# Interleaving the prompt's and the sample's attentions in 36 gate slots, with the sample's heads in four column tiles

## The diff under test

Twelve gates stay as they are. The other 36 become slots of one unrolled list (`SLOT_N` = 36) on every engine. In each slot comes the gate, then pieces of all four attentions at once: the prompt's window heads in slots 0 to 7, the prompt's memory heads in slots 9 to 13, the sample's key units in slots 0 to 4 (batches 0 to 3) and 7 to 11 (batches 4 to 7), its value units in 14 to 22 and 23 to 33, the sample's memory keys in 16 to 23 and its values in 24 to 31, one batch each.

For the sample, head h of a batch goes to column tile 32h, with the 8 query columns alone as stationary and rows 32h to 32h+7 of PSUM as output; four successive matmuls thus go to four column tiles. Group 0 and memory read their queries straight from `hb`; for groups 1 and 2 a small zero-padded `z` (two batches deep) stays. The softmax of four batches is done at once on 128 partitions x 4 rows of columns, without the multiply by the reciprocal until the output. The staging copies `q_st`, `v_st`, `mq_st`, `mv_st` and the buffers `zm`, `z4` are gone, and heads are picked by constants.

```diff
-NORM_G, WIN_G, MEM_G, MEMS_G, WINS_G = 12, 2, 2, 6, 4
+NORM_G = 12
+SLOT_N = 3 * KT - NORM_G
+W_SLOT, M_SLOT, S_SCORED, S_TURN = 0, 9, (4, 11), (6, 13)
+KM_SLOT, N_TURN, N_BACK, S_BACK = 16, (20, 24), (28, 32), (23, 34)
+def spread_units():
+    for first, slots in ((0, 5), (7, 5), (14, 9), (23, 11)):
+        n = 4 * UNITS
...
@@ block.sync @@
+            for s in range(SLOT_N):
+                if KM_SLOT <= s < KM_SLOT + 2 * NB:
+                    load_memory(s - KM_SLOT)
+                for m in UNITS_AT[s]:
+                    load_unit(m)
+                for r in range(2):
+                    n = 2 * (NORM_G + s + 2) + r
+                    if n >= 2 * NORM_G + 4:
+                        load(gates, n, Place(GATE0 + n))
...
@@ block.scalar @@
+            for s in range(SLOT_N):
+                gate(NORM_G + s)
+                if s < 2 * HG and s % 2:
+                    window_copy(s // 2)
+                if M_SLOT < s <= M_SLOT + MH:
+                    memory_copy(s - M_SLOT - 1)
+                if s < 2 * HG and s % 2 == 0:
+                    window_exp(s // 2)
+                if M_SLOT <= s < M_SLOT + MH:
+                    memory_exp(s - M_SLOT)
+                if s in S_SCORED:
+                    sample_exp(S_SCORED.index(s))
+                if s in (KM_SLOT + 3, KM_SLOT + 7):
+                    sample_memory_exp((s - KM_SLOT) // 4)
...
@@ block.vector @@
+            for s in range(SLOT_N):
+                gate(NORM_G + s)
...
+                if s < 2 * HG and s % 2 == 0:
+                    window_softmax(s // 2)
+                if M_SLOT <= s < M_SLOT + MH:
+                    memory_softmax(s - M_SLOT)
+                if s in S_SCORED:
+                    sample_max(S_SCORED.index(s))
...
@@ block.tensor @@
+            def unit(m):
...
+                for h in range(HG):
+                    rows_of = slice(32 * h, 32 * h + NS)
...
+                        query = hb[:, h, own(b)] if u == 0 else z[:, n % 2, u - 1, h, :]
+                        last = pe.matmul(ps[rows_of, 5 + block_n // 4, block_n % 4 * P:(block_n % 4 + 1) * P], query,
+                                         kv_h, start=u == 0 or GROUP_OF[u - 1] != g,
+                                         stop=u == UNITS - 1 or GROUP_OF[u + 1] != g, tile_position=(0, 32 * h))
...
+            new_scores()
+            for s in range(SLOT_N):
+                gate(NORM_G + s)
+                if s < 2 * HG and s % 2:
+                    window_turn(s // 2)
+                if M_SLOT < s <= M_SLOT + MH:
+                    memory_turn(s - M_SLOT - 1)
+                if s in S_TURN:
+                    sample_turn(S_TURN.index(s))
...
+                for m in UNITS_AT[s]:
+                    unit(m)
+                if KM_SLOT <= s < KM_SLOT + 2 * NB:
+                    sample_memory(s - KM_SLOT)
+                if s < 2 * HG and s % 2:
+                    window_mix(s // 2)
+                if M_SLOT < s <= M_SLOT + MH:
+                    memory_mix(s - M_SLOT - 1)
+                if s < 2 * HG and s % 2 == 0:
+                    window_scores(s // 2)
+                if M_SLOT <= s < M_SLOT + MH:
+                    memory_scores(s - M_SLOT)
```

More of the change, by code:

```diff
@@ L411, in _ @@
             first_of_stage(gates, GATE0)
[L412 to L454, removed]
+            rest_of_stage(gates, GATE0, 2 * NORM_G + 4)
@@ L745, in _, with window_copy @@
                 e.then_inc(a_exped, 1)
[L746 removed]
+            def window_copy(h):
                 act.wait_ge(a_turned, h + 1)
[L748 to L753 removed]
+                act.copy(pT[:, 0:3 * P], ps[:, 2, 0:3 * P])
+                act.copy(pT[:, 3 * P:9 * P], ps[:, 3:5, 0:3 * P]).then_inc(a_copied, 1)
@@ L779, in _ @@
[L779 to L788 removed]
+                act.copy(pT[:, 512 * (h % 2):512 * (h % 2) + 2 * NP], ps[:, 3, :]).then_inc(m_copied, 1)
@@ new lines, in sample_copy, with sample_out @@
+            def sample_copy(i):
+                for b in range(4):
+                    dve.wait_ge(s_turned, 4 * i + b + 1)
+                    dve.tensor_copy(pTs[i][:, b], strided(ps[:, 5 + b % 3, :], 0, [[P, 4], [32, HG], [1, NS]])
+                                    ).then_inc(pt_copied, 1)
+            def sample_out(i):
+                TT(s_stat(i, 5), s_stat(i, 3), s_stat(i, 4), ALU.add)
+                dve.drain()
+                dve.reciprocal(s_stat(i, 6), s_stat(i, 5))
+                dve.drain()
+                dve.wait_ge(v_done, 4 * (i + 1))
+                if i:
+                    dve.wait_ge(s_back, i)
+                for b in range(4):
+                    last = TS(osb[:, b, :], ps[:, 5 + i, b * P:(b + 1) * P], s_stat(i, 6)[:, b:b + 1], None, ALU.mult)
+                last.then_inc(s_out, 1)
@@ L1622, in _ @@
             gate(11)
-            with pe.Fori(0, HG) as h:
-                pe.wait_ge(a_staged, h + 1)
-                for g in range(G):
-                    def keys(n):
-                        return hb[:, bass.ds(h + (g * 12 + HG), 1), 0:n].rearrange("p o n -> p (o n)")
-                    pe.matmul(ps[:, 2, g * P:(g + 1) * P], q_st[:, g, 0:P], keys(P), start=True, stop=True)
-                    last = pe.matmul(ps[:, 3 + g // 2, (g % 2) * NP:(g % 2 + 1) * NP], q_st[:, g, P:NP], keys(NP),
-                                     start=True, stop=True)
+            GROUP_OF = [g for g in range(G) for _ in range(min(DILATIONS[g], NS))]
@@ new lines, in new_scores @@
+            def new_scores():
+                pe.wait_ge(vt_copied, 4 * G)
+                for i in range(2):
+                    for b in range(4):
+                        for g in range(G):
+                            at = b * NEW + g * 32
+                            for h in range(HG):
+                                last = pe.matmul(ps[32 * h:32 * h + NS, 6 + i, at:at + 32],
+                                                 hb[:, g * 12 + h, own(4 * i + b)],
+                                                 hb[:, g * 12 + HG + h, NP + 32 * i:NP + 32 * (i + 1)],
+                                                 start=True, stop=True, tile_position=(0, 32 * h))
+                last.then_inc(new_scored, 1)
@@ new lines, in sample_memory @@
+            def sample_memory(n):
+                b = n % NB
+                if n == 0:
+                    pe.wait_ge(m_kept, MH)
+                    pe.wait_ge(pt_copied, 8)
+                if n >= NB:
+                    pe.wait_ge(n_copied, b // 4 + 1)
+                pe.wait_ge(km_loaded[n % 2], 16 * (n // 2 + 1))
+                cols = slice(b % 2 * NM, (b % 2 + 1) * NM)
+                for half in range(2):
+                    for h in range(MH):
+                        at = (2 * h + half) * NM if n < NB else half * MH * MD + h * MD
+                        mine = hb[:, 36 + 2 * h + half, own(b)] if n < NB else pm[:, b, half, h, :]
+                        last = pe.matmul(ps[32 * h:32 * h + NS, km_bank(b), cols], mine, km[:, n % 2, at:at + NM],
+                                         start=half == 0, stop=half == 1, tile_position=(0, 32 * h))
+                last.then_inc(km_used, 1)
```

605 lines of the change are left out of this document (299 added, 306 removed).

## What the kernel has to compute

```
hcat = xn @ w_in                    # conv | q,k,v of 3 groups x 4 heads x 128 | memory q | 3 gates x 2048
# window attention, for each of 3 head groups, (window, dilation) = (128,1), (512,4), (2048,16):
#   prompt:  q,k,v of the 256 tokens, banded and causal
#   sample:  8 queries of a batch against 128 (dilated) keys of the batch's state buffer and 8 new keys
#   the groups' outputs are joined with weights proportional to their softmax denominators
# memory attention, 4 heads of 256: prompt against 256 computed memory tokens,
#   sample batch b against its own cached 256 keys and values
merged = sum_b sigmoid(gate_b) * branch_b         # the 48 gate tiles of 128 columns
h = x + merged @ w_out
y = h + peer_ffn(rmsnorm(h))
```

## The kernel as it stood

| | us |
|---|---|
| time, median of 3 runs (lowest to highest) | 3413.81 (3407.36 to 3418.07) |
| the profiled execution: its time, its span | 3407.62, 3406.0 |
| PE busy, share of the span | 3192.3, 94% |
| DVE, ACT, POOL busy | 2011.5, 1361.8, 250.6 |
| the four attention loops | 779 to 1452, 673 in all |
| moved by DMA, in all | 854.65 MB, mean 251 GB/s |

### One profiled run, no edit

One profiled execution on the slowest core, in us unless ns is written; L12 is line 12 of the kernel. 1 busy time (PEld: TensorE's weight loads), 2 busy tenths in 40 slices (PEclk: granted clock), 3 DMA queues, 4 the chain that ended last, 5 costly groups with the idle time before them and its releaser, 6 DMA issues.

```text
span 3406.0 us, 55208 instructions
## 1 busy us (share of the span) xinstructions
PE 3192.3 (94%) x20816; PEld 2945.4 (86%) x20816; DVE 2011.5 (59%) x3014; ACT 1361.8 (40%) x1797; POOL 250.6 (7%) x290
## 2 busy tenths in 40 slices
PE   5899998898788899999989999999999999999999
PEld 4799998678766788899989999999999877788777
DVE  4436887545322210166347998677776577778776
ACT  3343332354322100133333444577776344444434
POOL 1000010000000000011001111111110011101010
PEclk8999999899999999999989999999999999999999
DMA  5577887334354567688757888888888799999995
GB/s 165 154 262 273 279 278 144 113 113 147 117 183 167 165 222 235 206 299 278 258 190 262 303 279 279 286 321 314 325 309 310 261 330 322 349 337 355 323 340 188
DMA packets 227065, 854.65 MB, mean 251 GB/s; under 512 B 24704, under 2 KB 47248, under 8 KB 204992
## 3 DMA queue, kind: packets, MB, share of 16 engines
q1 hardware_dynamic: 182336, 563.68, 49.1%
q0 software_dynamic: 26976, 245.94, 20.2%
q10 hardware_dynamic: 17568, 42.48, 3.3%
HBM read 800.30 MB, written 139.26 MB: 276 GB/s over the span
## 4 chain that ended last, share of the span: by engine, by line
PE 74%; DMA 8%; DVE 7%; PEld 5%; ACT 3%; issue 2%; DVEq 1%; PEldq 1%; ACTq 0%; SPq 0%; POOL 0%; POOLq 0%
PE ps L1492 18%; PE ps L1494 17%; PE ps L1493 17%; DMA raw<-in_v_rows 6%; PE ps L1908 4%; PE ps L1909 4%; PE ps L1910 4%; DVE w_lo L917 3%; PE ps L1687 2%; PEld ps L1740 2%; PEld ps L1743 2%; PE ps L1873 2%; ACT w_hi L629 2%; PE ps L1594 1%; DMA raw<-in_w_proj 1%
## 5 line engine op out<-in xcount | busy, mean ns | idle before, releaser
L917 DVE TENSOR_TENSOR w_lo<-raw,w_hi 128x1024 fp32r<-128x1024 f32 x864 | 1057.2, 1224 | 932.8 <-ACT w_hi L629 926.8
L629 ACT ACTIVATE w_hi<-raw 128x1024 fp32r<-128x1024 f32 x864 | 912.0, 1059 | 1597.8 <-PE ps L1494 1229.0
L1492 PE MATMUL ps<-xs_hi,w_hi 128*128 128x320 f32 (+1 forms) x4672 | 1408.9, 302 | 47.3 <-ACT hb L671 10.4
L1493 PE MATMUL ps<-xs_lo,w_hi 128*128 128x320 f32 (+1 forms) x4672 | 1393.2, 298 | 0.0
L1494 PE MATMUL ps<-xs_hi,w_lo 128*128 128x320 f32 (+1 forms) x4672 | 1392.7, 298 | 0.0
L1492 PEld LDWEIGHTS ps<-xs_hi,w_hi 128*128 128x128 f32 x4672 | 892.4, 191 | 63.3 <-issue 43.0
L1493 PEld LDWEIGHTS ps<-xs_lo,w_hi 128*128 128x128 f32 x4672 | 892.6, 191 | 1.3
L1494 PEld LDWEIGHTS ps<-xs_hi,w_lo 128*128 128x128 f32 x4672 | 891.7, 191 | 0.0
L1908 PE MATMUL ps<-w_hi,cf_hi 128*128 128x512 f32 x1024 | 402.8, 393 | 14.3 <-DVE cf_lo L1445 14.3
L1909 PE MATMUL ps<-w_lo,cf_hi 128*128 128x512 f32 x1024 | 402.4, 393 | 0.0
L1910 PE MATMUL ps<-w_hi,cf_lo 128*128 128x512 f32 x1024 | 402.2, 393 | 0.0
(11 more groups left out here) (290 smaller groups left out, 2131.1 us busy)
## 6 DMA issues: line engine op xcount, KB each, us to landing
raw<-in_w_u SPq DMA_DIRECT2D x256, 512.0 KB, 4.7
raw<-in_v_rows SPq DMA_DIRECT2D x256, 512.0 KB, 6.2
raw<-in_w_gate_oproj SPq DMA_DIRECT2D x136, 512.0 KB, 4.0
raw<-in_w_proj SPq DMA_DIRECT2D x120, 512.0 KB, 5.0
o_sw_k<-in_sw_k POOLq DMA_DIRECT2D x32, 1020.0 KB, 7.6
o_sw_v<-in_sw_v POOLq DMA_DIRECT2D x32, 1020.0 KB, 6.8
kv<-in_k_units SPq DMA_DIRECT2D x104, 256.0 KB, 3.6
kv<-in_v_units SPq DMA_DIRECT2D x104, 256.0 KB, 3.6
```

Of the source, the lines that this page charges most:

```text
L629: A(w_hi[:, s, :], raw[:, s, :], ACT.Copy).then_inc(hi_done, 1)
L917: TT(w_lo[:, s, :], raw[:, s, :], w_hi[:, s, :].bitcast(F32), ALU.subtract).then_inc(lo_done, 1)
L1492: pe.matmul(out, a_hi, b_hi, start=start, stop=False)
L1493: pe.matmul(out, a_hi, b_lo, start=False, stop=False)
```

## Timing with the edit

The kernel now needs 5.3% less time.

| | before | after |
|---|---|---|
| time, median of 4 runs each (lowest to highest), us | 3414.58 (3407.36 to 3418.07) | 3231.23 (3222.79 to 3235.77) |
| the profiled execution: its time, its span | 3407.62, 3406.0 | 3235.01, 3233.4 |
| PE busy, share of the span | 3192.3, 94% | 3016.3, 93% |
| moved by DMA, mean GB/s | 251 | 264 |

The ratio is 0.947 [0.946, 0.949]: 183 us, 5.3%, faster. The forecast was 3215, so the kernel gained 16 us less than forecast, inside the likeliest case's own range (3185 to 3245). That the sum came out so near is in part luck: it priced several terms too high and one at nothing, and these errors had opposite signs. Both kinds show in the stages.

A forecast was written before the change was run, and what follows sets the result against it. It took serial TensorE work and waits as the bound: 386 work + 35 DMA + 33 softmax waits + 20 clock = 474 us instead of 673, 199 off, so 3215 us; likeliest case 3185 to 3245, full range 3165 to 3285.

The forecast's parts named there:

- The first rival: Units and memory: only two column tiles run together, 0.055 us per record, +40 us, 3255; chance 0.20.
- The rival that 8-column stationaries count as little work: Gates between units run at 1.2 GHz, up to 7.2 us more each, 3454 with all 36; slower: chance 0.03.
- DMA as a bound: No change, if DMA already bounds the stretch; its bytes need 346 us at 338 GB/s, against 673; chance 0.02.
- The terms of work: TensorE's work in the new stretch: gates, units, memory, prompt heads, new tokens and tile changes, 386 us.
- changeovers between column tiles and full array: Changing tiling twice in a slot: some 30 slots at 0.5 us, 15 us, between 0 and 30.
- `kv` waits in the key slots: Slots 0 to 4 and 7 to 11: units beyond eight buffers land late, about 2 us each, 20 us.
- byte-bound slots 16 to 31: DMA takes longer than TensorE's work: 9 us in slots 16 to 22, 6 in 23 to 31.
- waits for ACT's copies: TensorE idles before mixing where the sample's softmax joins: 13 us in slot 5, 10 in slot 12.
- clock: Half clock behind the new stretch's waits: 20 us added, between 5 and 50.
- SP's changed order: Gate blocks two slots ahead, issued behind the slot's units, cost nothing; with that cover gone, some 6 us a slot.
- The rival of longer chains: Gate splits sit behind softmaxes: eight more slots wait 5 us each, 35 more from the clock, 3290; chance 0.10.
- The warning at the prediction's end: Prediction fails if a gate exceeds 7.2 us, SP's order delays `raw`, or an ACT or DVE wait reaches gate size.

The follow-up runs named there:

- quarter of the bytes: The changed kernel, but every unit load after the first eight brings only 128 of its 512 columns: 3218.49 us, ratio 0.943.
- best version: The changed kernel with SP's gate blocks first, ACT's copies first, the sample's exponentials one slot later and key units over six slots each instead of five: 3144.14 us.
- blocks first: The changed kernel, with SP issuing the gate's two blocks before the slot's memory load and units: 3195.05 us, ratio 0.936.
- copy first: The changed kernel, with ACT copying `pT` before its roundings in the slots that have a copy, SP's order unchanged: 3198.13 us, ratio 0.936.
- and exponentials late: The `copy first` kernel, with the sample's exponentials one slot later, behind that slot's copy: 3182.62 us, ratio 0.931.
- all three list edits: The changed kernel with SP's gate blocks before the units, ACT's copy before its roundings, and the sample's exponentials one slot later: 3176.49 us, ratio 0.931.
- and even spread: The `all three list edits` kernel, with key units over six slots each instead of five, values and softmaxes moved accordingly: 3144.14 us, ratio 0.920.
- with six buffers: The `best version`, with 6 `kv` buffers instead of 8: 3189.57 us, ratio 0.933.
- even spread alone: The changed kernel with key units over six slots each and softmaxes moved, ACT's and SP's lists as they were: 3198.91 us, ratio 0.936.
- head-major order: The changed kernel, with up to eight units multiplied head by head, so that successive matmuls hit one column tile: 3337.56 us, ratio 0.978.

## Review

### Why the prediction was nearly right

**What held.** The gates: one takes 7.1 to 7.2 us at full clock, as below. The column tiles, at the 0.028 us taken. The first rival (two tiles together) put a record at 0.055, which no window shows. The waits of slots 5 and 12, 13 and 10 forecast, 12.3 and 8.4 measured, shown by moving the exponentials alone. The rival that 8-column stationaries count as little work: the late part ran at 1.00 with them in nearly every slot, and it is excluded. DMA as a bound: excluded by the quarter of the bytes and by the 382 GB/s of the late part.

**The terms against what was measured.** TensorE's busy time and its listed waits add up to the stretch: between 786 and 1280 us 402.5 + 92.5 = 495 of 494.

```profile
786.00:1280.00 494.00, 402.48 (x4077) 364.63 (x4068) 141.41 (x234) 143.60 (x221) 7.77 (x14) 0.89 0.67 244
```

The terms of work, 386, contained 15 for changeovers, so 371 without them. The best version is busy for 379.6 us with the same work; less some 9 for its changeovers that is 371 too, and it still holds a little half clock (0.98 in the mean), so the work was right to within that. The rest:

| term | forecast | measured |
|---|---|---|
| changeovers between column tiles and full array | 15 | 9: 30 slots at 0.3, see below |
| `kv` waits in the key slots | 20 | 25.7 |
| byte-bound slots 16 to 31 | 15 | 0: no wait for DMA behind slot 13 |
| waits for ACT's copies | 23 | 59.2 |
| smaller waits | 10 | 7.6 |
| clock | 20 | 22, what is left: 402.5 - 371 - 9 |

The differences are -6, +6, -15, +36, -2 and +2, together +21; 474 + 21 is the 495. The late part came some 22 us cheaper than summed (the 15 of bytes, its share of the changeovers, and a little work), the early part some 43 dearer.

**The step that failed** is the one on SP's changed order: "cost nothing". It asked whether the blocks come in time for the gate that multiplies them, and they do. It did not ask who else waits behind them. The first to touch a block is ACT, in a list in which the block's rounding stands ahead of the copy that TensorE needs now, a slot and a half before that gate. The price named for the case that the cover is gone, some 6 us a slot, is what the five slots then paid, 6.0 to 8.9 each, 38 together; with SP's order turned round they pay nothing, and the kernel gains 36. The warning at the prediction's end (SP's order delays `raw`; a wait for ACT of the size of a gate) is what the profile shows. The rival of longer chains had the place (each slot's split before the copy) and the size (eight slots of 5 us) but another cause, late blocks, not long softmaxes.

**The oversized terms.** A changeover was priced at 0.5 us a slot from the 0.3 us gap in the earlier trace rows. It costs 0.3 there and back. In the kernel before, a gate directly behind a gate (at 1053.68) starts 7.14 us after it; in the changed kernel, units start 7.24 us after their gate does:

```profile
1046.54:1053.68 7.14, 7.14 (x51) 7.14 (x50) 1.23 (x1) 1.06 (x1) 0.00 (x0) 1.00 0.94 355
1119.96:1127.20 7.24, 7.24 (x53) 7.05 (x49) 1.39 (x2) 0.50 (x2) 0.00 (x0) 1.00 1.06 408
```

The way back shows in the timelines, first of the kernel before (gate behind gate), then of the changed one (gate behind column-tiled records):

```profile
1053.68 0.31 PE L1492 MATMUL ps<-xs_hi,w_hi 128*128 128x320 f32 x1
1053.82 0.31 PE L1493 MATMUL ps<-xs_lo,w_hi 128*128 128x320 f32 x1
```
```profile
1129.49 0.41 PE L1547 MATMUL ps<-xs_hi,w_hi 128*128 128x320 f32 x1
1129.74 0.31 PE L1548 MATMUL ps<-xs_lo,w_hi 128*128 128x320 f32 x1
```

The second matmul follows the first by 0.25 us in place of 0.147, and the first itself comes 0.11 us later behind the last record than another group of four would. A gate behind full-array transposes pays neither: there the two distances add up to what the two records take in a row. Together with the 0.09 of the way out that is 0.3 us, in 30 slots 9. The Trainium skill's "TensorEngine Tiling (Array Packing)", section "Key Properties", has a change of tiling mode drain the engine; the traces agree with a small cost at each change, and do not show that draining is its cause. The byte limit was priced at 338 GB/s, the rate of a late stage, which was what that stage asked for and not the most that the stream can give.

**The clock term** was 20 and came to some 22, inside its range of 5 to 50. It goes with the waits, but not at a fixed rate. Here are the stretches, from the twelfth gate's last matmul to the last slot's, with TensorE's waits in them:

| kernel | stretch, us | TensorE's waits, us | mean clock |
|---|---|---|---|
| the change | 496.6 | 92.5 | 0.89 |
| blocks first | 453.6 | 59.0 | 0.94 |
| copy first | 455.7 | 56.6 | 0.93 |
| and exponentials late | 432.1 | 39.2 | 0.95 |
| all three list edits | 435.6 | 41.2 | 0.95 |
| and even spread | 404.6 | 23.5 | 0.98 |
| with six buffers | 450.1 | 50.4 | 0.94 |
| even spread alone | 458.5 | 66.5 | 0.93 |
| quarter of the bytes | 479.5 | 80.4 | 0.91 |

Every stretch changed by more than its waits. Where mainly waits for ACT went, a microsecond of them was worth 1.1 to 1.3; where short waits for `kv` went or came, 1.4 (quarter of the bytes), 1.7 (six buffers) and 1.8 (even spread on top of the list edits). The even spread alone, which took away some of both, lies between, at 1.5. The clock column moves with it each time. Why short waits should weigh more is open.

**Left open.** The executions profiled here differ outside the stretch too, with the same code there: 775.9 to 783.1 us before it and 1955 to 1970 behind it, so that whole times say less of the change than the stretches do. Why was not traced. That column-tiled work lets later records pass earlier ones is read from start times only.

### What to carry to other kernels

When a transfer is moved behind others in a queue, don't ask only when its final user needs it: find the first instruction that waits for it, and read what stands behind that instruction in its engine's list, for that is what becomes late. Put short hand-overs that another engine waits for ahead of prefetch work that can wait, and fill a slot with no more pieces than there are buffers. A microsecond of TensorE's waits was worth 1.1 to 1.8 us of the stretch here.

### What the runs showed of the hardware

- Four column tiles of 8-column float32 stationaries run side by side: 48 records of 128 columns in 1.32 us, four times the rate of one tile, but only if successive matmuls change tile; in head-major order 48 took 4.05.
- A round trip from the full array to column tiles and back cost 0.3 us: 0.09 on the way out, 0.11 on the way back, and 0.10 at the first matmul of the gate behind it.
- The Trainium skill's "TensorE: Matmul & The Clock Gate", section "Part 3: Packing small matmuls", says that matmuls start and end strictly in program order. With a head's two records adjacent, that would leave two tiles at a time. The traces differ: four records start within 0.02 us, and in head-major order four pairs start together at a change of head. Within one tile records are 0.109 us apart.
- DMA reached 382 GB/s over 133 us at a DMA share of 1.00, 13% over the fastest stage shown before.
- The late part of the stretch, with TensorE never idle, ran at a granted 1.00, 2.4 GHz, with 8-column stationaries between the gates; the early part, with 90 us of waits in 295, was granted 0.82, a mean of both levels.
